# Twenty projections of the attention made in the last steps of the delta rule, and an attention that starts a step ahead of its scores

## The diff under test

The first twenty items leave the attention's step list and are made in the delta rule's steps from `16 * NSB + 6` on: first eight items of values, then eight of keys and four of queries. ScalarE's squares and norms and VectorE's finishes go with them. Their results lie in a new buffer `lead`, which both stages see; in the delta rule it also holds `prw`, `dgw` and `xtok`, which are no longer used by then. The attention's input weights are converted in every step instead of every second one, and in another order. The attention starts at step -1; its bias pieces are converted in that step, the output weights on VectorE in steps 0 to 3, the others on GpSimd from step 4. The load of the third block of input rows moves to the attention's start. The diff is cut: context, the buffers' other uses and renamed waits are left out.

```diff
@@ -135,6 +135,10 @@
+            lead = SB(s12, "lead", [128, 11312], BF16)
+            lead_k = [lead[:, 2048 * i:2048 * i + 2048].rearrange("p (h n) -> p h n", h=4) for i in range(2)]
+            lead_q = lead[:, 4096:6144].rearrange("p (h n) -> p h n", h=4)
+            lead_v = [lead[:, 6144 + 2080 * i:8224 + 2080 * i].rearrange("p (t h c) -> p t h c", t=4, h=8) for i in range(2)]
@@ -142,7 +146,7 @@
                 TPRE = npre * TT
-                dgw = SB(s1, "dgw", [128, 12, 4, 64], BF16)
+                dgw = lead[:, 6192:9264].rearrange("p (f j n) -> p f j n", f=12, j=4)
                 id64 = SB(s1, "id64", [128, 64])
@@ -162,7 +166,7 @@
-                prw = SB(s1, "prw", [128, 12, 516], BF16)
+                prw = lead[:, 0:6192].rearrange("p (f n) -> p f n", f=12)
@@ -334,7 +338,33 @@
-                WEIGHT = {16 * NSB + 2 + 2 * w: w for w in range(12)}
+                WEIGHT = {16 * NSB + 2 + w: w for w in range(12)}
+
+                lead_sq = [view(14336 + 512 * i, 512) for i in range(2)]
+                lead_nr = [view(6144 + 1024 * i, 1024, F32) for i in range(2)]
+                s_lj, s_lq, s_lp, s_lr, s_le, s_lf, s_lv = sems(s1, "lj lq lp lr le lf lv")
+                LEAD = [("v", j, p) for j in range(2) for p in range(4)]
+                LEAD += [("k", j, p) for j in range(2) for p in range(4)] + [("q", 1, p) for p in range(4)]
+                LBANK, NBANK, USER, LPROJ, LNORM, LDONE = [], [], [], {}, {}, {}
+                r_ = 16 * NSB + 6
+                bank_user = [None, None]
+                for x_, (k_, j_, p_) in enumerate(LEAD):
+                    apart = r_ >= 4 * T + 20
+                    b_ = x_ % 2 if k_ == "v" or apart else 0
+                    LBANK.append(b_)
+                    USER.append(bank_user[b_])
+                    bank_user[b_] = ("f", x_ + 1)
+                    LPROJ[r_] = x_
+                    if k_ == "v":
+                        LDONE[r_] = x_
+                        r_ += 2 if x_ == 7 else 1
+                    else:
+                        LNORM[r_ + 1] = x_
+                        LDONE[r_ + 1] = x_
+                        NBANK.append((6, None) if apart else (1, bank_user[1]))
+                        if not apart:
+                            bank_user[1] = ("r", x_ - 7)
+                        r_ += 1 if apart else 2
@@ -606,6 +636,42 @@
+                    def lead_wait(user):
+                        if user is None:
+                            e.wait_ge(s_si, NSI[-1])
+                        elif user[0] == "f":
+                            e.wait_ge(s_lf, user[1])
+                        else:
+                            e.wait_ge(s_lr, user[1])
+
+                    def lead_project(x):
+                        kind, j, p = LEAD[x]
+                        bank, U = ps[LBANK[x]], uA[j]
+                        if x in (0, 8, 16):
+                            e.wait_ge(s_ac, 4 + x // 2)
+                        if x == 0:
+                            e.wait_ge(s_ua, 32)
+                        lead_wait(USER[x])
+                        for kt in range(8):
+                            if kind == "v":
+                                m = e.matmul(bank[:, 0:512], lhsT=U[:, kt, p * 128:(p + 1) * 128], rhs=WinA[:, kt, 1024:1536], start=(kt == 0), stop=(kt == 7))
+                            else:
+                                c0 = (512 if kind == "k" else 0) + 128 * p
+                                m = e.matmul(bank[:, 0:512], lhsT=WinA[:, kt, c0:c0 + 128], rhs=U[:, kt, :], start=(kt == 0), stop=(kt == 7))
+                        m.then_inc(s_lj, 1)
+
+                    def lead_norm(x):
+                        c = x - 8
+                        b_, user = NBANK[c]
+                        e.wait_ge(s_lq, c + 1)
+                        if c:
+                            e.wait_ge(s_lr, c)
+                        if b_ == 6:
+                            e.wait_ge(s_PT, T - TPRE)
+                        else:
+                            lead_wait(user)
+                        e.matmul(ps[b_][:, 0:512], lhsT=blk_bf[:], rhs=lead_sq[c % 2], start=True, stop=True).then_inc(s_lp, 1)
+
@@ -641,6 +707,10 @@
                                     project(*x_)
+                            if a in LNORM:
+                                lead_norm(LNORM[a])
+                            if a in LPROJ:
+                                lead_project(LPROJ[a])
                             if 0 <= m < T // 2:
@@ -734,11 +804,31 @@
-                        c0 = (512, 1024, 0)[w // 4]
+                        c0 = (1024, 512, 0)[w // 4]
...
+
+                    def lead_square(x):
+                        c = x - 8
+                        if c == 0:
+                            e.wait_ge(s_pde, NSB)
+                        e.wait_ge(s_lj, x + 1)
+                        if c >= 2:
+                            e.wait_ge(s_lp, c - 1)
+                        e.activation(out=lead_sq[c % 2], in_=ps[LBANK[x]][:, 0:512], func=AF.Square).then_inc(s_lq, 1)
+
+                    def lead_norm(x):
+                        c = x - 8
+                        if c == 0:
+                            e.wait_ge(s_pco, NSB)
+                        e.wait_ge(s_lp, c + 1)
+                        if c >= 2:
+                            e.wait_ge(s_lf, x - 1)
+                        e.activation(out=lead_nr[c % 2], in_=ps[NBANK[c][0]][:, 0:512], func=AF.Ln, bias=EPS, scale=1.0 / 64).then_inc(s_lr, 1)
+                        e.wait_ge(s_lr, c + 1)
+                        e.activation(out=lead_nr[c % 2], in_=lead_nr[c % 2], func=AF.Exp, scale=-0.5).then_inc(s_le, 1)
@@ -824,6 +914,10 @@
+                            if a in LNORM:
+                                lead_norm(LNORM[a])
+                            if a in LPROJ and LPROJ[a] >= 8:
+                                lead_square(LPROJ[a])
@@ -906,6 +1000,20 @@
+
+                    def lead_finish(x):
+                        kind, j, p = LEAD[x]
+                        bank = ps[LBANK[x]]
+                        if x == 0:
+                            e.wait_ge(s_lv, 1)
+                            e.wait_ge(s_hl, NCV[-1])
+                        if kind == "v":
+                            e.wait_ge(s_lj, x + 1)
+                            e.tensor_copy(out=lead_v[j][:, p, :, 0:64], in_=bank[:, 0:512].rearrange("p (h d) -> p h d", h=8)).then_inc(s_lf, 1)
+                        else:
+                            e.wait_ge(s_le, x - 7)
+                            dst, g_ = (lead_k[j], kg) if kind == "k" else (lead_q, qg8)
+                            e.scalar_tensor_tensor(out=dst[:, p, :], in0=bank[:, 0:512], scalar=g_, in1=lead_nr[x % 2], op0=ALU.mult, op1=ALU.mult).then_inc(s_lf, 1)
@@ -1033,6 +1141,8 @@
                                 silu(q)
+                            if a in LDONE:
+                                lead_finish(LDONE[a])
@@ -1214,6 +1324,11 @@
                                 clear_state()
+                            if a == 16 * NSB + 1:
+                                e.wait_ge(s_pc, NCV[-1])
+                                e.wait_ge(s_sx, 4 * NSB)
+                                e.wait_ge(s_hl, NCV[-1])
+                                e.memset(lead[:, 6144:10304], 1.0).then_inc(s_lv, 1)
                             if a in CONV:
@@ -1224,14 +1339,14 @@
-                        e.dma_start(out=xtok[:], in_=xs[i * 128:(i + 1) * 128, :]).then_inc(s_xt, 16)
+                        e.dma_start(out=xtok, in_=xs[i * 128:(i + 1) * 128, :]).then_inc(s_xt, 16)
...
-                        c0 = (512, 1024, 0)[w // 4]
+                        c0 = (1024, 512, 0)[w // 4]
@@ -1288,7 +1403,6 @@
                                 load_weight(WEIGHT[a] + 2)
-                    e.wait_ge(s_ua, 32)
@@ -1322,9 +1436,9 @@
-                akT = [SB(s1, f"akT{i}", [128, 4, 512], BF16) for i in range(3)]
-                aqT = [SB(s1, f"aqT{i}", [128, 4, 512], BF16) for i in range(2)]
-                vaug = [SB(s1, f"vaug{i}", [128, 4, 8, 65], BF16) for i in range(3)]
+                akT = lead_k + [SB(s1, "akT2", [128, 4, 512], BF16)]
+                aqT = [SB(s1, "aqT0", [128, 4, 512], BF16), lead_q]
+                vaug = lead_v + [SB(s1, "vaug2", [128, 4, 8, 65], BF16)]
@@ -1354,18 +1468,13 @@
-                A0, A1 = -14, 5 * NT + 9
+                A0, A1 = -1, 5 * NT + 9
...
-                first = [("k", 0, p) for p in range(4)] + [("k", 1, p) for p in range(4)] + [("q", 1, p) for p in range(4)]
-                first += [("v", 0, p) for p in range(4)] + [("v", 1, p) for p in range(min(4, NT))]
-                for m, x_ in enumerate(first):
-                    ITEMS.append(x_)
-                    STEP.append(A0 + m)
@@ -1411,8 +1520,13 @@
-                    e.wait_ge(s_wc, min(w + 1, NEARLY))
-                    if w >= NEARLY:
+                    if w < 3:
+                        e.wait_ge(s_wc, w + 1)
+                    elif w < NHEAD:
```

(43 more changed lines are left out.)

## What the kernel has to compute

```python
def reference(...):                      # x: 2 x 8192 x 1024, one layer
    u = rms_norm(h, mix_norm_gain[layer])
    proj = u @ w_in[layer]
    aq, ak, av, dqkv, dgate, da, db = jnp.split(proj, SPLITS, axis=-1)
    o_att = chunked_rel_attention(aq, ak, av, ...)   # 8 heads of 64, own chunk + 8 before of 64 frames, q and k RMS-normed
    o_att = rms_norm(o_att, att_out_gain[layer])
    dqkv = causal_short_conv(dqkv, dn_conv_w[layer])
    o_dn = gated_delta_rule(dq, dk, dv, log_decay, beta)   # 4 heads of 128, state carried over chunks
    o_dn = rms_norm(o_dn, dn_out_gain[layer]) * jax.nn.silu(dgate)
    mixed = jnp.concatenate([o_att, o_dn], axis=-1) @ w_out[layer]
    h = h + mixed
    z = rms_norm(h, ffn_norm_gain[layer]) @ w_ff1[layer]
    h = h + jnp.square(jax.nn.relu(z)) @ w_ff2[layer]
```

## The kernel as it stood

| | |
|---|---|
| time, median of 3 runs | 1659.53 us (1573.02 to 1682.54) |
| the profiled execution, its own time | 1570.64 us |
| span of its slowest core (core 5) | 1569.6 us |
| spans of the cores | 1468.1 to 1569.6 us |
| busy on core 5 | TensorE 1377.0 us (88%), ScalarE 758.3 (48%), GpSimd 688.9 (44%), VectorE 604.7 (39%) |

### Its profile

One profiled execution on the slowest core, in us unless ns is written; L12 is line 12 of the kernel. 1 busy time (PEld: TensorE's weight loads), 2 busy tenths in 40 slices (PEclk: granted clock), 3 DMA queues, 4 the chain that ended last, 5 costly groups with the idle time before them and its releaser, 6 DMA issues. The chain is left out here.

```text
span 1569.6 us, 41260 instructions; the slowest of 8 cores (1468.1 to 1569.6 us)
## 1 busy us (share of the span) xinstructions
PE 1377.0 (88%) x15006; PEld 842.3 (54%) x15006; DVE 604.7 (39%) x1148; ACT 758.3 (48%) x1523; POOL 688.9 (44%) x973
## 2 busy tenths in 40 slices
PE   2688888999999998759887888759999999999998
PEld 1245555555565555523443444328676577577563
DVE  1348676565676767833333333442000000100101
ACT  5356666566566556755645556515342242233220
POOL 3566575656465654357443331107242243144130
PEclk9789999999999998669999999969999999999999
DMA  8634233132230201335353453574012022112101
GB/s 247 183 115 129 70 123 123 46 106 69 83 109 2 83 3 69 109 109 187 95 173 113 147 172 124 184 246 175 15 68 81 14 68 81 41 50 73 55 15 69
DMA packets 50487, 157.99 MB, mean 101 GB/s; under 512 B 5728, under 2 KB 5728, under 8 KB 48736
## 3 DMA queue, kind: packets, MB, share of 16 engines
q1 hardware_dynamic: 50272, 155.16, 30.7%
HBM read 129.98 MB, written 25.17 MB: 99 GB/s over the span
## 5 line engine op out<-in xcount | busy, mean ns | idle before, releaser
L1938 POOL TENSOR_TENSOR aT<-arena 128x256 bf16<-128x256 f32 x288 | 177.5, 618 | 296.9 <-ACT arena L1886 296.4
L585 PE MATMUL ps<-uA,WW 128*128 128x512 bf16 x800 | 204.9, 399 | 33.1 <-ACT WW L723 10.6
L1886 ACT ACTIVATE arena<-ps 128x256 f32<-128x256 f32 x288 | 110.3, 384 | 181.1 <-PE ps L1833 175.8
L585 PEld LDWEIGHTS ps<-uA,WW 128*128 128x128 bf16 x800 | 75.5, 102 | 122.9 <-issue 60.8
L1583 ACT ACTIVATE PT<-ps 128x512 bf16<-128x512 f32 x160 | 86.6, 594 | 83.1 <-PE ps L1473 82.0
L773 ACT ACTIVATE prw<-ps 128x512 bf16<-128x512 f32 x100 | 60.0, 600 | 113.1 <-PE ps L585 111.9
L1929 DVE TENSOR_TENSOR arena<-ps,arena 128x512 f32<-128x512 f32 x36 | 24.9, 691 | 226.4 <-PE ps L1848 226.4
L1833 PE MATMUL ps<-arena,W1a 128*128 128x256 bf16 x960 | 107.4, 275 | 2.0 <-PEq L1315 2.0
L1444 PE MATMUL ps<-uA,WW 128*128 128x512 bf16 x352 | 86.0, 389 | 21.1 <-PEq L140 7.9
L1833 PEld LDWEIGHTS ps<-arena,W1a 128*128 128x128 bf16 x960 | 94.6, 99 | 14.8 <-issue 2.2
L663 ACT ACTIVATE ABt<-ps 128x1024 bf16<-128x1024 f32 x76 | 77.4, 1019 | 36.5 <-PE ps L396 32.2
(11 more groups left out here) (287 smaller groups left out, 3249.6 us busy)
## 6 DMA issues: line engine op xcount, KB each, us to landing
arena<-w_ff SPq DMA_DIRECT2D x64, 512.0 KB, 4.6
arena<-xsT SPq DMA_DIRECT2D x36, 512.0 KB, 4.2
out<-arena SPq DMA_DIRECT2D x36, 512.0 KB, 3.2
arena<-out SPq DMA_DIRECT2D x34, 512.0 KB, 4.7
xtok<-xs SPq DMA_DIRECT2D x32, 512.0 KB, 4.6
arena<-w_in SPq DMA_DIRECT2D x28, 512.0 KB, 5.0
arena<-xs SPq DMA_DIRECT2D x18, 512.0 KB, 5.5
u_keep<-uA SPq DMA_DIRECT2D x6, 1024.0 KB, 6.3
```

The costliest lines, as they stand in the source:

```text
L585: m = e.matmul(bank[:, 0:512], lhsT=Wc(kt, c0, c0 + 128), rhs=U[:, kt, :], start=(kt == 0), stop=(kt == 7))
L1886: e.activation(out=rz[z % 2], in_=ps[z % 4][:, 0:SBT], func=AF.Relu).then_inc(s_rz, 1)
L1938: e.tensor_tensor(out=aT[ob % 2][:, ft, :], in0=rz[z % 2], in1=rz[z % 2], op=ALU.mult).then_inc(s_aT, 1)
```

## Forecast, written ahead of the run

The delta rule's tail was taken as bound by a chain of small ScalarE and VectorE operations, not TensorE. About 27 us saved at the attention's start less 22 us of tail gave 1566 us against the profiled 1570.6; range 1545 to 1660 us.

## On the chip

About level: a run takes 0.34% more time than it did.

| | before | after |
|---|---|---|
| median, 18 runs each | 1572.92 us | 1577.38 us |
| lowest | 1568.2 us | 1573.66 us |
| ratio after to before | | 1.0034, 95% interval 1.0022 to 1.0046 |
| profiled execution, span of core 5 | 1569.6 us | 1573.9 us |

The kernel became 0.34% slower: a small loss, but clear of the noise. The medians here and in the table of the experiments are of all executions, and those before and of four of the experiments' kernels include some in which a whole group of cores ran slower (before, up to 1726 us), which the ratios leave out: the ratios are what is to be compared.

The account below looks back on a forecast made before the run.

Parts of the forecast that it names:

- its terms for the attention's opening: At the attention's start: some 7 us waiting for bias pieces, perhaps 5 us on VectorE, perhaps 3 us saved by six items.
- The steps without scores go away: Attention's start: fourteen steps without scores, from first projection at 686.92 us to first scores at 722.6, are removed, saving 35.7 us.
- The tail of the delta rule grows by 22 us: Delta rule's last steps: twenty items of eight matmuls, plus squares, norms and finishes for twelve, lengthen them by 22 us.
- The large matmuls raise the clock: Delta rule's tail: the added matmuls were expected to raise TensorE's granted clock from 0.50 and shorten the work already there.
- the prediction's way to the other side: Delta rule's tail: clock stays at half, items cost 71 us, tail grows by 60, kernel about 1605 us; slower had chance 0.14.
- Three engines near 50 us of work hand over to each other: Delta rule's tail: TensorE, ScalarE and VectorE each hold near 50 us of work in a 40 us stretch, passing work between them.
- The failing step: Attention's start: bias pieces ready about 12 us in, some 7 us of it waiting; VectorE behind eight output-weight loads, perhaps 5 us.
- the 3 us for them: Attention's steps 0 to 5: removing the six items there saves perhaps 3 us, as ScalarE's exponentials fill those steps anyway.

## Review

### Why the prediction was wrong

The prediction was 1566 us, some 5 us faster; the kernel took 1577.38 us, and is 0.34% slower than before. Most of its mechanism held, but its terms for the attention's opening made half of what was measured, and the one for the tail was somewhat small; as the forecast was a small difference of large terms, that was enough to turn its sign.

- **The steps without scores go away.** It counted 35.7 us from the attention's first projection to its first scores. Measured on core 5: from the delta rule's last product to the first scores 43.9 us before, 8.3 after, 35.6 us less. Right.
- **The tail of the delta rule grows by 22 us.** Measured 25.5 us on core 5 (246.8 to 272.3), 24 to 32 over the cores. With the twenty items left out the tail took 249.6 us and the kernel 0.988 of before: all but 2.8 us of the growth is theirs. The term was a little small.
- **The large matmuls raise the clock.** They did: 0.98 of full speed from 640 to 680 us, where it had been 0.58; with the items left out it was 0.50, and with the matmuls of all items but none of the work behind keys and queries 1.00. The Trainium skill's page "TensorE: Matmul & The Clock Gate" (What's actually happening) says that "the default state is throttled, and activity releases the throttle"; these rows agree, the two levels being 1.2 and 2.4 GHz. So the prediction's way to the other side, a clock that stays at half and a tail longer by 60 us, didn't come.
- **Three engines near 50 us of work hand over to each other.** This named the right kind of cost. With the matmuls of all items kept, and squares, norms and finishes of the twelve key and query items left out, the tail's growth fell from 25.5 to 10.4 us and the kernel by 20 us. No engine was full in the changed kernel: from 660 to 680 us ScalarE was busy 13.9 us of 20 and TensorE 14.8. An item of keys or queries takes 3.2 us there, where its matmuls with the step's own take 2.0, because the norm matmul waits for ScalarE's square of the projection just made (8.8 us of waiting in the tail). Taking this one wait away (a norm that reads the square of the item before) left the time at 1.0034: now the projection waited for the PSUM bank that VectorE's finish frees (8.9 us), and with two banks in turn an item again took 3.2 us. How the 15 us divide into waiting and into ScalarE's and VectorE's own work isn't separated by a run.
- **The failing step: 7 us of waiting for the bias pieces and perhaps 5 for VectorE in the attention's opening, less 3 us for six items gone from its steps, 9 us net.** From the first scores to the first output projection core 5 took 46.7 us instead of 28.7, 18 us net, and the other large cores 12.2 to 16.3 us more. The bias pieces themselves were well guessed (ready some 12 us after the start; the first value product came 12.4 us after the first scores). What it didn't follow is who else stands in line behind the loads: a fill of 0.3 us on GpSimd, which each group of value products needs, stood behind the bias conversions (8.35 us of waiting, where it had been 1.16) and then behind a feed-forward weight whose load was 18.8 us away (5.83 us). Without the eleven loads the opening took 36.3 us and the kernel 0.9986; with the bias conversions gone from GpSimd too, 31.6 us, and the kernel 0.9937. What is left is 2.9 us over the kernel before, although six items are gone from these steps, so the 3 us for them aren't seen. The granted clock was 0.50 there at first, where it had been 1.00, and the pipeline starts empty; no run parts the two.

With 18 in place of 9 in the opening and 25.5 in place of 22 in the tail, the prediction's 5 us faster become 7 to 8 us slower; 4.3 us came back on core 5 later in the attention. That last part is not the same on all cores (from 4 us less to 6 us more), and no run tells its cause.

The main cause of the outcome: the 35.6 us of preparation that the change takes out of the attention had been hiding loads and conversions and had used TensorE well (36.5 us busy of 40 from 700 to 740 us). The same work in the delta rule's tail costs 25.5 us, of which 15.1 went with the squares, norms and finishes of twelve items; and the opening became 18.0 us longer, of which 10.4 went with the eleven loads and 4.7 more with the bias conversions. With both taken away, as far as these edits do it, the kernel takes 1543.07 us, 0.9813 of before.

### What to carry to other kernels

A stretch that only prepares is often also the cover under which loads, conversions and fills of other engines are done; before it is moved, list for every engine what is in its queue during that stretch, in order, and which small instruction stands behind a load there. Work that is put into idle time must be priced by the time until the next piece may start, not by the busy time that it adds to any engine. Here that was the way from a projection over its square to the norm, 3.2 us an item, and close behind it the 5.7 us for which an item holds one of two banks. Look for the second limit before taking away the first: here removing one wait only moved the wait.

### What the runs showed of the hardware

VectorE and GpSimd slow each other down when both convert weights. Without the loads, VectorE's eight output-weight conversions took 12.18 us in one piece, 1.5 us each; GpSimd's three bias conversions took 6.94 us beside them, where in the changed kernel, with VectorE waiting, they took 5.60, and its two small fills 1.65 us instead of 0.55. With the bias conversions left out of GpSimd too, the same eight on VectorE took 5.39 us, 0.7 us each. The eight in the two kernels:

```profile
712.11 12.18 DVE L1730 TENSOR_SCALAR Wout<-arena,smallt 128x1024 bf16<-128x1024 f32 x8 [1.33 <-PEq L144]
```

```profile
714.45 5.39 DVE L1730 TENSOR_SCALAR Wout<-arena,smallt 128x1024 bf16<-128x1024 f32 x8
```

The Trainium skill's page "SBUF — State Buffer" (SBUF: two separate sides) says that VectorE and GpSimd share one pair of ports, which for some forms of VectorE's instructions is an exclusive lock, held for the whole instruction. The doubled time of VectorE's conversions agrees with that; the fills, which read nothing, were slower too.
